# Hybrid decoder step on eight cores: bias row later, history on ScalarE, paired scans, earlier projections, one RMS sum per tile

**Trace summary.** How to read it: one execution, slowest core, us unless ns; L and a number is a source line. 1 busy time by engine, 2 the same in 40 slices (tenths; PEclk the granted TensorE clock), 3 DMA queues, 4 the chain that set the end, 5 groups by cost and what they waited for, 6 DMA issues and landing times.

```text
span 1917.1 us, 27993 instructions; the slowest of 8 cores (1904.2 to 1917.1 us)
## 1 busy us (share of the span) xinstructions
PE 1588.2 (83%) x8430; PEld 738.9 (39%) x8430; DVE 1336.1 (70%) x2545; ACT 768.6 (40%) x1280; POOL 118.5 (6%) x82
## 2 busy tenths in 40 slices
PE   2546564479799989988998899899989999996994
PEld 0212221144344444443444345444534444443531
DVE  1887898767665886588568847883887388746525
ACT  1776766735322542254234423541453155313100
POOL 2200002000100010001000100020002000100000
PEclk9766676679899999999999999999999999997997
DMA  9997971263533254335423542355144614531532
GB/s 173 148 130 100 117 96 49 25 113 92 175 120 91 82 186 138 73 92 189 137 60 104 197 131 47 115 187 144 46 128 163 170 33 136 176 113 58 177 94 82
DMA packets 92986, 224.54 MB, mean 117 GB/s; under 512 B 16708, under 2 KB 36292, under 8 KB 92104
## 3 DMA queue, kind: packets, MB, share of 16 engines
q1 hardware_dynamic: 63272, 180.82, 30.2%
q0 software_dynamic: 29568, 41.93, 17.7%
HBM read 246.88 MB, written 37.10 MB: 148 GB/s over the span
## 4 chain that ended last, share of the span: by engine, by line
PE 54%; DVE 23%; issue 13%; ACT 6%; DMA 3%; DVEq 1%; ACTq 0%; POOL 0%; SPq 0%; POOLq 0%
PE ps L704 16%; PE ps L666 10%; PE ps L681 9%; PE ps L722 5%; DVE lt L1108 4%; PE ps L376 4%; DVE bnst L1410 2%; DVE lt L1156 2%; PE ps L412 2%; DVE hs_sb L1108 2%; PE ps L599 2%; DMA w_in_sb<-w_in 2%; DVE xh L1108 2%; DVE wgu L1108 2%; PE ps L398 1%
## 5 line engine op out<-in xcount | busy, mean ns | idle before, releaser
L666 PE MATMUL ps<-h1T,wgu 128*128 128x512 bf16 x1408 | 354.7, 394 | 27.8 <-DVE hs_sb L1108 17.4
L681 PE MATMUL ps<-h1T,wgu 128*128 128x512 bf16 x1408 | 343.1, 384 | 0.0
L704 PE MATMUL ps<-wdn,hidT 128*128 128x512 bf16 x1408 | 318.0, 379 | 0.0
L666 PEld LDWEIGHTS ps<-h1T,wgu 128*128 128x128 bf16 x1408 | 135.5, 101 | 199.8 <-issue 71.5
L681 PEld LDWEIGHTS ps<-h1T,wgu 128*128 128x128 bf16 x1408 | 140.0, 99 | 171.2 <-issue 13.3
L704 PEld LDWEIGHTS ps<-wdn,hidT 128*128 128x128 bf16 x1408 | 132.0, 98 | 159.2 <-issue 14.7
L998 ACT ACTIVATE hs_sb<-ps 128x512 f32<-128x512 f32 x176 | 104.3, 593 | 200.5 <-PE ps L666 136.8
L1108 DVE SCALAR_TENSOR_TENSOR xh<-xh,st,vrow_sb 128x1024 f32<-128x1024 f32 (+1 forms) x132 | 168.7, 1283 | 7.6 <-DVE st L1432 0.5
L1108 DVE SCALAR_TENSOR_TENSOR hs_sb<-hs_sb,ps 128x512 f32<-128x512 f32 x176 | 120.2, 683 | 76.0 <-ACT hs_sb L998 60.0
L1108 DVE SCALAR_TENSOR_TENSOR xh<-xh,ps 128x512 f32<-128x512 f32 (+1 forms) x66 | 40.9, 681 | 171.1 <-PE ps L704 123.0
L1108 DVE SCALAR_TENSOR_TENSOR hidT<-hs_sb,ps 128x512 bf16<-128x512 f32 x176 | 120.9, 687 | 38.5 <-DVE hs_sb L1108 19.8
(11 more groups left out here) (234 smaller groups left out, 2145.4 us busy)
## 6 DMA issues: line engine op xcount, KB each, us to landing
wgu<-wgu_b SPq DMA_DIRECT2D x176, 512.0 KB, 4.0
wdn<-wdn_b SPq DMA_DIRECT2D x176, 256.0 KB, 2.7
xh<-xmain SPq DMA_DIRECT2D x32, 512.0 KB, 5.4
yp<-xh SPq DMA_DIRECT2D x32, 512.0 KB, 5.8
wgu_b<-w_gu POOLq DMA_DIRECT2D x6, 1536.0 KB, 35.6
xh<-xpreT POOLq DMA_DIRECT2D x8, 1024.0 KB, 25.4
hidT<-xmainT POOLq DMA_DIRECT2D x8, 1024.0 KB, 14.0
vrow_sb<-vrow SPq DMA_DIRECT2D x1, 3204.0 KB, 19.8
```

Of the source, the lines that this page charges most:

```text
L666: m = pe.matmul(bG[:, :], wgu[:, sl, 0, k, :], h1T[:, k, :], start=k == 0, stop=k == 7)
L681: m = pe.matmul(bU[:, :], wgu[:, sl, 1, k, :], h1T[:, k, :], start=k == 0, stop=k == 7)
L704: m = pe.matmul(ps[s][:, :], hidT[:, f, s * 128:(s + 1) * 128], wdn[:, i % 4, f2, :], start=f == 0, stop=f == NF - 1)
```

**Timings so far.**

| what | before |
|---|---|
| median of 3 runs | 1919.71 us (1918.29 to 1920.57) |
| the profiled execution: its time, its span | 1918.62 us, 1917.1 us |
| PE, DVE, ACT busy over the span | 83%, 70%, 40% |
| 60 to 100 us: DVE, ACT busy of 40 us | 33.66, 30.69 |
| 250 to 300 us: DVE, ACT, PE busy of 50 us; DMA share | 44.31, 34.11, 27.95; 0.53 |
| 300 to 350 us: DVE, ACT busy of 50 us; DMA share | 41.98, 29.81; 0.13 |
| 480 to 500 us: PE busy of 20 us; granted clock | 11.34; 0.74 |
| 600 to 650 us: PE, DVE, ACT busy of 50 us | 47.90, 42.60, 24.01 |

**Task.**

```python
z = x @ w_in + b_in
xr, gate, q, k, v = split(z)
x_ext = concat([conv_hist, xr]);  xc = causal_conv(x_ext, conv_w, conv_b)        # width 4
r, i = sigmoid(xc @ w_a + b_a), sigmoid(xc @ w_x + b_x)                          # block diagonal
a = exp(-8 * r * softplus(-lambda));  u = sqrt(1 - a**2) * (i * xc)
h_t = a_t * h_{t-1} + u_t                                                        # scan over time
y_lru = gelu(gate) * h
y_attn = sliding_window_attention(rope(q), rope(k), v, sinks)                    # window 128
mixed = concat([rms_norm(y_lru, g_lru), rms_norm(y_attn, g_attn)])
h1 = layer_norm(ALPHA * x + mixed @ w_out + b_out)
h2 = layer_norm(ALPHA * h1 + (silu(h1 @ w_gate) * (h1 @ w_up)) @ w_down)
# outputs also: last 3 rows of x_ext, last h, last 128 rotated k and v, for prompt and sample
```

**Patch.**

- The bias row (one row of 6408 values, broadcast to 128 partitions) is loaded behind the first input weights and the second x tile, not ahead; the sample's states and rows wait for the weights too.
- The three columns of convolution history are written and saved by ScalarE ahead of each evacuation of the x branch (out of PSUM, in two alternating buffers), no longer by VectorE in the convolution. In the front's last tile the flag is applied as that copy's scale.
- In the front both blocks' `u_second` come first, then both scans, then both carries.
- The first main tile's gate projections and evacuations move within the front's last steps; the second main tile's x-branch projections, their evacuations and one gate projection move from the join into the front's end.
- For the RMS norm of the recurrence, VectorE adds the squares of the four blocks, and 4 matmuls with ones sum them; before there were 16, between an opening and a closing zero matmul.
- The attention's PV accumulation starts with its first matmul and not with a zero matmul.
- The copies of the sample's k and v windows in HBM (2 x 1 MB) are issued ahead of the first FFN weights, no longer in step 8 of the first FFN.

```diff
-SQS = (8, 9, 16, 17)
+SQ_ADD = (9, 16, 16)
+SUMS = 17
+    def sq_of(T, c):
+        return gates[c] if c < 2 and T != SMP else slot_of(T, c).y1
...
-        def ssq_open(T):
-            pe.matmul(ssq_ps(T), zero_f[:, 0:nt], ones_f[:, 0:8], start=True, stop=False)
-        def sum_sq(T, c):
-            pe.wait_ge(*l_a[T, c, "YQ"])
-            for s in range(nsub):
-                m = pe.matmul(ssq_ps(T)[:, 2 * s:2 * s + 2], sl.y1[:, s * nt:(s + 1) * nt], ones_f[:, 0:2],
-                              start=False, stop=False)
+        def sum_sq(T):
...
+                pe.wait_ge(*l_v[T, 3, "QA"])
+                for s in range(nsub):
+                    m = pe.matmul(ssq_ps(T)[:, 2 * s:2 * s + 2], gates[0][:, s * nt:(s + 1) * nt], ones_f[:, 0:2], start=True, stop=True)
+            m.then_inc(*l_p.tick(T, "SSQ"))
...
             lru_gates(M0, 3)
+            pe.wait_ge(*xt_lane(M0 + 1)[M0 + 1])
+            for c in range(4):
+                pe.wait_ge(*(l_a[M0, c, "GE"] if c < 2 else l_a[M0, 3, "TI"]))
+                proj_fm(M0 + 1, c, c * 128, xr_ps(M0 + 1, c), "XR")
             pe.wait_ge(*a_v[M0, 3, 1, "SCL"])
-            ssq_open(M0)
-            for c in range(4):
-                sum_sq(M0, c)
-            ssq_close(M0)
+            sum_sq(M0)
+            pe.wait_ge(*l_a[M0 + 1, 0, "XE"])
+            proj_fm(M0 + 1, 0, 512, gt_ps(M0 + 1, 0), "GT")
...
-                pe.matmul(ob[:, 0:260], zero_b[:, 0:128], zero_b[:, 0:260], start=True, stop=False)
             pe.wait_ge(*a_v[n, it, "MSK"])
...
-                              start=False, stop=ib == 1 and g == 3)
+                              start=ib == 0 and g == 0, stop=ib == 1 and g == 3)
...
         def xr_evac(T, c):
+            sl = slot_of(T, c)
...
+                ac.wait_ge(*l_a[T - 1, c, "HS"])
...
+            if T != SMP:
+                if T == M0:
+                    ac.wait_ge(*c_flag.all())
+                    ac.activation(sl.xe[:, 0:3], hist[:, (T - 1) % 2, c, :], AF.Identity, scale=flag[:, 0:1]).then_inc(*l_a.tick(T, c, "HX"))
+                else:
+                    ac.copy(sl.xe[:, 0:3], hist[:, (T - 1) % 2, c, :]).then_inc(*l_a.tick(T, c, "HX"))
+                ac.activation(hist[:, T % 2, c, :], xr_ps(T, c)[:, 509:512], AF.Identity, bias=fm(C_BXR + c)).then_inc(*l_a.tick(T, c, "HS"))
+            ac.activation(sl.xc, xr_ps(T, c), AF.Identity, bias=fm(C_BXR + c)).then_inc(*l_a.tick(T, c, "XE"))
...
+            xr_evac(M0 + 1, 0)
+            xr_evac(M0 + 1, 1)
             rms_sqrt(M0)
+            xr_evac(M0 + 1, 2)
+            xr_evac(M0 + 1, 3)
...
         def conv(T, c):
-                ve.tensor_copy(sl.xe[:, 0:hw], ht).then_inc(*l_v.tick(T, c, "HX"))
-            ve.wait_ge(*l_v[T, c, "HX"])
             ve.wait_ge(*l_a[T, c, "XE"])
-            ve.tensor_copy(ht, sl.xe[:, ncol:ncol + hw]).then_inc(*(s_v.tick(c, "HS") if T == SMP else l_v.tick(T, c, "HS")))
...
+        def sq_add(T, c):
+            ve.wait_ge(*l_a[T, c, "YQ"])
+            if c > 1:
+                ve.wait_ge(*l_v[T, c - 1, "QA"])
+            ve.tensor_tensor(gates[0], gates[0], sq_of(T, c), ALU.add).then_inc(*l_v.tick(T, c, "QA"))
...
             for c in (c0, c0 + 1):
                 u_second(T, c)
+            for c in (c0, c0 + 1):
                 scan(T, c)
+            for c in (c0, c0 + 1):
+                carry(T, c)
...
-        ve.wait_ge(*c_vrow.all())
         front()
...
         sp.dma_start(out=ident_f[:], in_=ident_d).then_inc(*c_early.tick("ident"))
...
+        sp.wait_ge(*c_wxr[1].all())
...
+        sp.wait_ge(*xt_lane(1)[1])
         sp.dma_start(out=vrow[:], in_=vrow_d[0].partition_broadcast(128)).then_inc(*c_vrow.tick())
...
             x_load(M0, s)
+        sp.dma_start(out=ks[:, 0:124, :], in_=ck[:, 4:128, :]).then_inc(*d_out.tick("ksc"))
+        sp.dma_start(out=vs[:, 0:124, :], in_=cv[:, 4:128, :]).then_inc(*d_out.tick("vsc"))
         sp.wait_ge(*l_p[M0, "SSQ"])
...
-                if f == 8 and T == M0:
-                    sp.dma_start(out=ks[:, 0:124, :], in_=ck[:, 4:128, :]).then_inc(*d_out.tick("ksc"))
-                    sp.dma_start(out=vs[:, 0:124, :], in_=cv[:, 4:128, :]).then_inc(*d_out.tick("vsc"))
```

More of the change, by code:

```diff
@@ L184, in emit @@
     vaug = sb("vaug", [128, 5, 2, 65], BF16)
-    hist = sb("hist", [128, 4, 3])
+    hist = sb("hist", [128, 2, 4, 3])
     hcar = sb("hcar", [128, 4])
@@ L387, in lru_gates @@
             pe.matmul(i_ps(T, c), wxb_sb[:, c, :], sl.xb, start=True, stop=True).then_inc(*l_p.tick(T, c, "I"))
-        def ssq_open(T):
-            nt = n_of(T)[2]
-            pe.matmul(ssq_ps(T), zero_f[:, 0:nt], ones_f[:, 0:8], start=True, stop=False)
-        def sum_sq(T, c):
+        def sum_sq(T):
             _, nsub, nt = n_of(T)
-            sl = slot_of(T, c)
-            pe.wait_ge(*l_a[T, c, "YQ"])
-            for s in range(nsub):
-                m = pe.matmul(ssq_ps(T)[:, 2 * s:2 * s + 2], sl.y1[:, s * nt:(s + 1) * nt], ones_f[:, 0:2],
-                              start=False, stop=False)
[L400 to L404, removed]
+            if T == SMP:
+                for c in range(4):
+                    pe.wait_ge(*l_a[T, c, "YQ"])
+                    m = pe.matmul(ssq_ps(T)[:, 0:2], slot_of(T, c).y1, ones_f[:, 0:2], start=c == 0, stop=c == 3)
+            else:
[3 more added lines that the diff above has]
+            m.then_inc(*l_p.tick(T, "SSQ"))
         def qkv_proj(T, s, q):
@@ L493, in side @@
                 pe.wait_ge(*q_a[NT_PRE - 1, 3, "KTC"])
-                ssq_open(T)
-                for c in range(4):
-                    sum_sq(T, c)
-                ssq_close(T)
+                sum_sq(T)
                 pe.wait_ge(*l_a[T, 3, "TI"])
@@ L565, in front @@
                     side(4 * u + h)
+                    if u + 1 == NU:
+                        pe.wait_ge(*l_a[M0, 2 + h, "XE"])
+                        proj_fm(M0, h, 512 + h * 128, gt_ps(M0, h), "GT")
                 for h in range(2):
@@ L568, in front @@
                         front_xr((u + 1) // 2, 2 * ((u + 1) % 2) + h)
[L569 to L574, removed]
+                if u + 2 == NU:
+                    for c in (2, 3):
+                        pe.wait_ge(*a_a[M0, 12 + c, "EXP"])
                         proj_fm(M0, c, 512 + c * 128, gt_ps(M0, c), "GT")
@@ L630, in mix @@
                 pe.wait_ge(*q_a[n, 3, "KTC"])
-                ssq_open(n)
             for c in range(4):
-                if k == SQS[c]:
-                    sum_sq(n, c)
                 if k == GATE[c]:
                     lru_gates(n, c)
-            if k == SQS[3]:
-                ssq_close(n)
+            if k == SUMS:
+                sum_sq(n)
             if ATT_AT <= k < ATT_AT + 8:
@@ L743, in proj @@
         def proj(n, before):
-            pe.wait_ge(*xt_lane(n)[n])
-            for c in range(4):
-                if before > M0:
+            if before > M0:
+                pe.wait_ge(*xt_lane(n)[n])
+                for c in range(4):
                     pe.wait_ge(*f_v[before - 1, 1, c, "DN"])
[L749 to L752, removed]
+                    proj_fm(n, c, c * 128, xr_ps(n, c), "XR")
             for dh in range(2):
@@ L758, in proj @@
             for c in range(4):
-                pe.wait_ge(*l_a[n, c, "XE"])
-                proj_fm(n, c, 512 + c * 128, gt_ps(n, c), "GT")
+                if before > M0 or c:
+                    pe.wait_ge(*l_a[n, c, "XE"])
+                    proj_fm(n, c, 512 + c * 128, gt_ps(n, c), "GT")
             for s in range(2):
@@ L800, in pe_program @@
         for c in range(4):
-            m = pe.transpose(ps[0][0:3, c * 128:(c + 1) * 128], hist[:, c, :], ident_f[:, :])
+            m = pe.transpose(ps[0][0:3, c * 128:(c + 1) * 128], hist[:, (TEND - 1) % 2, c, :], ident_f[:, :])
         m.then_inc(*s_p.tick("CP"))
@@ L809, in xr_evac @@
         def xr_evac(T, c):
-            ac.wait_ge(*l_p[T, c, "XR"])
+            sl = slot_of(T, c)
+            ac.wait_ge(*l_p[T, 3 if T == SMP else c, "XR"])
             if T > 0:
                 ac.wait_ge(*l_v[T - 1, c, "U1"])
-            elif T == SMP:
-                ac.wait_ge(*l_p[T, 3, "XR"])
-            ac.activation(slot_of(T, c).xc, xr_ps(T, c), AF.Identity, bias=fm(C_BXR + c)).then_inc(*l_a.tick(T, c, "XE"))
+                ac.wait_ge(*l_a[T - 1, c, "HS"])
+            elif T == 0:
+                ac.wait_ge(*i_v["kz"])
+            if T != SMP:
+                if T == M0:
+                    ac.wait_ge(*c_flag.all())
+                    ac.activation(sl.xe[:, 0:3], hist[:, (T - 1) % 2, c, :], AF.Identity, scale=flag[:, 0:1]).then_inc(*l_a.tick(T, c, "HX"))
+                else:
+                    ac.copy(sl.xe[:, 0:3], hist[:, (T - 1) % 2, c, :]).then_inc(*l_a.tick(T, c, "HX"))
+                ac.activation(hist[:, T % 2, c, :], xr_ps(T, c)[:, 509:512], AF.Identity, bias=fm(C_BXR + c)).then_inc(*l_a.tick(T, c, "HS"))
```

(66 more changed lines are left out.)

**Effect.** Change in run time: -1.7%.

The changed kernel took 1889.66 us (median of four) against 1920.14 us. The ratio is 0.9834, 95% interval 0.9806 to 0.9861: 1.7% faster, half of what was forecast (1862 us) and just outside the stated 1838 to 1888 us. The profiled execution took 1886.53 us.

The account below looks back on a forecast made before the run. It took four stretches as bound by different things: start by loads, front mostly by VectorE, first FFN by weights, steady tiles by TensorE. Gains 10 + 10 + 10 + 31 = 61 us gave 1859, stated as 1862 us for overlap, range 1838 to 1888.

Parts of the forecast that it names:

- Steady tiles: Seven tiles after the first FFN, taken as bound by TensorE: net 4.5 us a tile faster, 31 us in all.
- worst case: Slower, chance 0.04: ScalarE's pieces lengthen front and join, the late sum stalls TensorE 5 us a tile; 1930 us.
- Zero matmuls: In the steady tiles, 13.6 us over six tiles but overlapping their neighbours: about 1 us a tile gained by dropping them.
- Join: In each steady tile, ScalarE's history pieces sit ahead of casts already waited for: about 1.5 us a tile lost.
- Start: Until the first w_in block lands, a 31.87 us wait: bias row moved behind w_in, 10 us gained.
- Front: History copies leave VectorE, part returning as waiting, and paired scans hide only short gaps: 10 us gained.
- Cache copies: First FFN, 16.83 us wait for gate/up weights behind two 1 MB copies: moving these into the front gains 8 us.
- Early projections: Projections begun in the front's end: 2 us gained, as that work already ran under VectorE's evacuation.
- ScalarE against VectorE in the front: Part of the slower case: ScalarE's added pieces lengthen the front's ScalarE-VectorE loop about 0.8 us in each of 18 steps.

**Why the prediction was half right.**

**Measured outcome and its main cause.** The kernel became 1.7% faster, 1889.7 instead of 1920.1 us. Up to the end of the first FFN's gate/up loop 43.8 us were won, where 30 were forecast. Three causes were shown by undoing each alone: the history copies off VectorE (undone, 1905.1 us), the scans in pairs (undone, 1899.1 us) and the 2 MB of cache copies out of the first FFN (undone together with the bias row's later load, 1898.6 us, most of it in the first FFN's gate/up loop). Only half of the forecast came because of one line: the single sum of squares stands in step 17 of the gate/up loop, ahead of matmuls that do not need it, and TensorE waits there for VectorE's last add. With nothing but that sum and its read one step later the loops took 100.7 us instead of 105.0 and the kernel 0.9669 of the time before instead of 0.9834. That this is close to the forecast's 0.970 is luck: the six loops then give 17 us where 27 were forecast for them, and the stretches ahead of them more than forecast.

**Steady tiles, forecast 31 us faster; the six loops got 8.9 us longer in all. This is the step that failed.** The forecast took the tiles as "bound by TensorE", which was busy 47.9 of 50 us there, and counted 3.2 us a tile for twelve fewer sum matmuls and 2 us for fewer waits. In most gate/up steps VectorE sets the pace: a step without attention took 4.21 us with VectorE busy 4.20 us of it, before and after alike. A step with a block's sum matmuls in it and without took the same 4.51 us, so the time taken off TensorE (3.1 us a tile) bought nothing there. With the old sixteen matmuls put back in the tiles alone, the loops took 102.0 us instead of 105.0 and the kernel 1867.0 us: the new sum, counted as a gain, cost 3 us a tile. The three added squares went to the engine that sets the pace; one add lengthened its step by 0.60 us. The prediction did say that one wait "stays, now behind two more VectorE adds", and still counted 2 us gained for the waits. That wait alone cost 3.4 us a tile in idle, and with the sum one step later 4.3 us a tile went from the loop's length. The prediction's worst case named this very stall, at 5 us a tile; it belonged in the likely case.

**Zero matmuls, forecast 1 us a tile.** They were not undone alone. With the sums as before but without zero matmuls in the attention, its steps 18 to 21 took 17.5 us against 17.8 us before, and the down loop, into which its second half is woven, 40.9 against 41.2 us: some 0.6 us a tile at most.

**Join, forecast 1.5 us a tile lost.** ScalarE's history pieces cost it about 0.3 us a tile (from the last down matmul to the first gate matmul 41.5 us before and 41.8 after; 41.4 with the copies back on VectorE). Off VectorE, the same copies shortened each gate/up loop by 2.3 us (107.3 us with them back, 105.0 without). The prediction gave this nothing.

**Start, forecast 10 us.** The first matmul did come 10.8 us earlier. With the old order of loads it came at 31.3 us again, and yet the first FFN began only 1.7 us later. The term was sized by the first wait; but the DMA engines are busy in the first 60 us in either order (mean share 1.05 before, 1.02 after), and the later columns of the input weights, which the sample's projections need, landed no sooner. So TensorE, having started earlier, stood still for them for 16 us in the slowest core (up to 100 us it waited 33.8 us for loads in the old order and 42.5 us in the new).

**Front, forecast 10 us, with pairing for "only short gaps".** VectorE was rightly seen as the engine to relieve, but the sizes were too small: the front's last scan ended 36.8 us earlier and the first FFN began 34.7 us earlier. Undone alone, the pairing cost 12.9 us at the last scan (its six VectorE instructions had gone from 4.95 to 3.91 us), so the part put at next to nothing was the largest; the history cost 7.4 us and the order of the loads 3.9. The last step, in which the gate projections and evacuations were moved, fell from 15.0 to 9.0 us; that part was not undone alone, so its cause is only argued. The single effects need not add up, and some 7 us stay open.

**Cache copies, forecast 8 us:** 7 to 10 us, right. **Early projections, forecast 2 us:** nothing is seen in the kernel's time; with them back in the join it took 1888.2 us, and the 2.0 us by which the first FFN then began later are less than the same front varies from run to run. They wait for their x tile (19.3 us in the chain of waits) and hold up the sum of the first main tile behind them.

**ScalarE against VectorE in the front:** the fear that ScalarE's added pieces would lengthen the loop did not come true; it carried 17.1 us of them there, and with them back on VectorE the front got longer.

**What to carry to other kernels.**

A TensorE that is busy 95% of a loop need not be what paces it: compare each step's time with the busy time of the engine that feeds the step after next, and take work off that one. A wait that serves only later work is put behind everything that does not need it, since on an in-order queue one step's delay can win more than the idle it showed. A load moved off the start is worth what the last load that the work waits for moves, not what the first wait shrinks by.

**What the runs showed of the hardware.**

Independent work between dependent VectorE instructions is not small change. A scan that reads the product just written waited 0.24 us, and the six instructions of a step cost 4.95 us in dependent order and 3.91 us in pairs. The Trainium skill's page "VectorE: DVE Perf Modes", section "The DRAIN you can't avoid", says of eight chained copies that a semaphore after each of them, compared with one after the last, costs nothing extra. That does not carry over to this chain: the same instructions with other neighbours took 1.0 us less, and the measurement decides.

Scans in the steady tiles took 1.28 us when alone and 3.26 us, in the stretch below, when GpSimd was adding the residual. VectorE's timeline of the changed kernel:

```profile
661.11 3.26 DVE L1165 TENSOR_TENSOR_SCAN lt<-lt,hcar 128x512 f32<-128x512 f32 x1 [0.24 <-DVE lt L1123]
...
666.65 2.81 DVE L1123 SCALAR_TENSOR_TENSOR lt<-lt 128x512 f32<-128x512 f32 x1
669.70 1.28 DVE L1165 TENSOR_TENSOR_SCAN lt<-lt,hcar 128x512 f32<-128x512 f32 x1 [0.24 <-DVE lt L1123]
```

and GpSimd's:

```profile
660.95 2.34 POOL L1631 TENSOR_TENSOR xh<-xh,vrow_sb 128x1024 f32<-128x1024 f32 x1 [111.33 <-DMA xh<-xmain]
666.56 2.34 POOL L1631 TENSOR_TENSOR xh<-xh,vrow_sb 128x1024 f32<-128x1024 f32 x1 [3.27 <-DMA xh<-xmain]
```

Each stretched instruction began just after a GpSimd add and ended about its own length after that add's end (663.29 plus 1.28 is 664.57; it ended at 664.37). The Trainium skill's page "SBUF — State Buffer", section "SBUF: two separate sides", says that a GpSimd instruction that reads SBUF and a VectorE instruction with two SBUF inputs exclude each other for a whole instruction; the trace agrees, with 2 us lost on a 1.28 us scan. The kernel before has such stretches too (a product of 0.69 us took 2.75 us beside a GpSimd add); what they add to the difference was not measured.
